# Turning attention probabilities on VectorE and through DRAM instead of on TensorE

## What was changed

VectorE transposes 32x32 blocks of the probabilities in place of job C; the result goes to DRAM and comes back with its partition groups exchanged, and one ScalarE copy puts it in the order that D reads. The normalised outputs of heads 0 to 2 go the same way in place of job E; head 3 keeps E. The sync engine issues the new transfers between the weight loads.

```diff
-YB_SPLIT = {20: (0, 1), 24: (2,), 26: (3,)}
+YB_SPLIT = {20: (0,), 22: (1,), 25: (2,), 26: (3,)}
+MOVED = HEADS - 1
...
-    ATT.setdefault(ATT0 + 3 * _h + 2, []).append(("C", _h))
 for _h in range(HEADS):
     ATT.setdefault(ATT0 + 3 * _h + 3, []).insert(0, ("D", _h))
-    ATT.setdefault(ATT0 + 3 * _h + 4, []).insert(0, ("E", _h))
+    if _h >= MOVED:
+        ATT.setdefault(ATT0 + 3 * _h + 4, []).insert(0, ("E", _h))
...
+IN_ORDER_AT = {ATT0 + 3 * _h + 3: _h for _h in range(HEADS)}
+TURN_AT = {ATT0 + 3 * _h + 6: _h for _h in range(HEADS)}
+OUT_AT = {ATT0 + 3 * _h + 8: _h for _h in range(MOVED)}
...
+        moved = s_sb[:, 0, :].rearrange("p (a t j) -> p t a j", a=4, j=32)
+        att_t = s_sb[:, 1, :].rearrange("p (t q) -> p t q", q=P)
...
+            def turn(h):
+                n = line.part * HEADS + h
+                sp.wait_ge(vector_done, line.at(f"turned{h}"))
+                sp.dma_start(att_dram[n % 2], s_sb[:, 1, :]).then_inc(att_out, 16)
+                sp.wait_ge(att_out, 16 * (n + 1))
+                for b in range(4):
+                    sp.dma_start(s_sb[32 * b:32 * b + 32, 0, :].rearrange("i (a f) -> i a f", a=4),
+                                 att_dram[n % 2].rearrange("(a i) f -> i a f", a=4)[:, :, 320 * b:320 * b + 320]
+                                 ).then_inc(att_in, 16)
+            def move_output(h):
+                n = line.part * MOVED + h
+                sp.wait_ge(vector_done, line.at(f"oturned{h}"))
+                sp.dma_start(o_dram[n % 2], tmp[:, 3, :]).then_inc(o_out, 16)
+                sp.wait_ge(o_out, 16 * (n + 1))
+                for b in range(4):
+                    sp.dma_start(q_sb[32 * b:32 * b + 32, h, :].rearrange("i (a f) -> i a f", a=4),
+                                 o_dram[n % 2].rearrange("(a i) f -> i a f", a=4)[:, :, P * b:P * b + P]
+                                 ).then_inc(o_in, 16)
             for g in range(2, TOTAL):
+                line.begin(g // NU)
+                if g % NU in TURN_AT:
+                    turn(TURN_AT[g % NU])
+                if g % NU in OUT_AT:
+                    move_output(OUT_AT[g % NU])
                 sp.wait_ge(gpsimd_done if tail_by_pool(g - 2) else vector_done, line.at(of_unit("tail", g - 2)))
                 sp.dma_start(raw[:, g % 2, :], units[g]).then_inc(weights_in[g % 2], 16)
...
+                    if h < MOVED:        # ScalarE, heads of the outputs
+                        act.wait_ge(o_in, 64 * (l * MOVED + h + 1))
+                        op(in_order(y_hd[:, h, :]), turned_rows(q_sb[:, h, :]), ACT.Identity, (f"yb_head{h}",),
+                           scale=col(l, "sub_g"))
...
                                 op(view, view, ACT.Tanh, (f"th_g{pos}_{j + i}",), (f"raw_g{pos}_{j + i}",),
                                    scale=0.5, bias=col(l, "gate_b", BRANCH_OF[pos] * KD + j + i))
+                            if k in IN_ORDER_AT:
+                                h = IN_ORDER_AT[k]
+                                act.wait_ge(att_in, 64 * (l * HEADS + h + 1))
+                                op(att_t.rearrange("p t (a j) -> p t a j", a=4), moved, labels=(f"att{h}",))
...
-                        elif job == "C":
-                            for (bank, c0), o, w in (((4, 0), 0, 512), ((5, 0), 512, 384), ((6, 0), 896, 384)):
-                                op(att_t[:, o:o + w], ps[:, bank, c0:c0 + w], labels=(f"att{h}",), needs=(f"C{h}",))
...
+                op(lambda: dve.transpose(s_sb[:, 1, :].rearrange("p (b t i) -> p t b i", b=4, i=32),
+                                         s_sb[:, 0, :].rearrange("p (t b i) -> p t b i", b=4, i=32)), f"turned{h}")
...
+                        if h < MOVED:
+                            if l * MOVED + h:
+                                dve.wait_ge(o_out, 16 * (l * MOVED + h))
+                            op(lambda: dve.transpose(tmp[:, 3, :].rearrange("p (b j t) -> p t b j", b=4, j=32),
+                                                     tmp[:, 2, :].rearrange("p (t b i) -> p t b i", b=4, i=32)),
+                               f"oturned{h}")
...
-                        tail(y_tl[:, h, :], q_sb[:, h, :], y_hd[:, h, :], f"yb_tail{h}", (f"yb_head{h}",))
+                        if h < MOVED:
+                            tail(in_order(y_tl[:, h, :]), turned_rows(q_sb[:, h, :]), in_order(y_hd[:, h, :]),
+                                 f"yb_tail{h}", (f"yb_head{h}",), col(l, "sub_g"))
+                        else:
+                            tail(y_tl[:, h, :], q_sb[:, h, :], y_hd[:, h, :], f"yb_tail{h}", (f"yb_head{h}",))
...
                     elif h:              # TensorE, part A
-                        pe.wait_ge(scalar_done, line.at(f"att{h - 1}"))
+                        pe.wait_ge(vector_done, line.at(f"sc_freeB_{h - 1}"))
...
-                elif job == "C":
-                    pe.wait_ge(vector_done, line.at(f"probs{h}"))
-                    for kb in range(TB):
-                        ...
-                            i = pe.transpose(ps[:, bank, c:c + P], s_sb[:, 0, s0:s0 + P], ident[:])
                 elif job == "D":
                     pe.wait_ge(scalar_done, line.at(f"att{h}"))
-                    pe.wait_ge(vector_done, line.at(f"ot{h - 1}" if h else "c_norm3"))
+                    pe.wait_ge(vector_done, line.at(f"o_raw{h - 1}" if h else "c_norm3"))
                     for qb in range(TB):
                         for kb in range(qb + 1):
-                            c = AO[kb] + P * (qb - kb)
-                            i = pe.matmul(misc[:, P * qb:P * qb + P], att_t[:, c:c + P], v_sb[:, kb, P * h:P * h + P],
+                            i = pe.matmul(misc[:, P * qb:P * qb + P], att_t[:, SO[qb] // P + kb], v_sb[:, kb, P * h:P * h + P],
                                           start=kb == 0, stop=kb == qb)
```

More of the change, by code:

```diff
@@ L254 @@
 YA_ROUNDED = CLN + 5
-AO = [0, 512, 896, 1152]
-AT_AT = [(4, 0), (5, 0), (6, 0), (6, 256)]
+IN_ORDER_AT = {ATT0 + 3 * _h + 3: _h for _h in range(HEADS)}
+TURN_AT = {ATT0 + 3 * _h + 6: _h for _h in range(HEADS)}
+OUT_AT = {ATT0 + 3 * _h + 8: _h for _h in range(MOVED)}
 C_IN, C_OUT = (0, 1, 4, 5), (2, 3, 0, 6)
@@ L387, in build @@
         s_sb = sb("s_sb", [P, 2, 1280])
-        att_t = s_sb[:, 1, :]
+        moved = s_sb[:, 0, :].rearrange("p (a t j) -> p t a j", a=4, j=32)
+        att_t = s_sb[:, 1, :].rearrange("p (t q) -> p t q", q=P)
         strip = s_sb[0:HEADS, 0, 0:NREL + 1]
@@ L433, in build @@
         wsbs_dram = nc.dram_tensor("wsbs_dram", (DEPTH, 2, P, S), F32).ap()
+        att_dram = nc.dram_tensor("att_dram", (2, P, 1280), F32).ap()
+        o_dram = nc.dram_tensor("o_dram", (2, P, S), F32).ap()
         resid_dram = nc.dram_tensor("resid_dram", (P, KD, S), F32).ap()
@@ L449, in build @@
             sem("wsbs_in"), sem("resid_out"), sem("resid_in"), sem("mem_in"))
+        att_in, att_out = sem("att_in"), sem("att_out")
+        o_in, o_out = sem("o_in"), sem("o_out")
         bias_in = [sem("bias_in0"), sem("bias_in1")]
@@ L458, in col, with turned_rows, in_order @@
             return pv_all[:, lay, c:c + n]
+        def turned_rows(view):
+            return view.rearrange("p (q t) -> p t q", t=TB)
+        def in_order(view):
+            return view.rearrange("p (t q) -> p t q", t=TB)
         def banks(e):
@@ L781, in heads_of_outputs @@
                         act.wait_ge(tensor_done, line.at("B3"))
-                    op(y_hd[:, h, :], q_sb[:, h, :], labels=(f"yb_head{h}",), needs=(f"ot{h}",))
+                    if h < MOVED:
[3 more added lines that the diff above has]
+                    else:
+                        op(y_hd[:, h, :], q_sb[:, h, :], labels=(f"yb_head{h}",), needs=(f"ot{h}",))
             for l in range(DEPTH):
@@ L1098, in scores @@
                     w = P * (qb + 1)
-                    free = (f"C{h - 1}", f"D{h - 1}") if h else ()
+                    free = (f"D{h - 1}",) if h else ()
                     op(lambda: dve.tensor_tensor_reduce(
@@ L1119, in combine @@
                     op(lambda: dve.scalar_tensor_tensor(s0, s1, rc[:, 4 + qb:5 + qb], s0, ALU.mult, ALU.add),
-                       f"probs{h}", independent=min(qb, 1))
+                       independent=min(qb, 1))
+                op(lambda: dve.transpose(s_sb[:, 1, :].rearrange("p (b t i) -> p t b i", b=4, i=32),
+                                         s_sb[:, 0, :].rearrange("p (t b i) -> p t b i", b=4, i=32)), f"turned{h}")
             def conv_taps(taps):
@@ L1743, in attention @@
                     line.done(i, f"{job}{h}")
-                elif job == "C":
-                    pe.wait_ge(vector_done, line.at(f"probs{h}"))
-                    for kb in range(TB):
[L1747 to L1750, removed]
-                            i = pe.transpose(ps[:, bank, c:c + P], s_sb[:, 0, s0:s0 + P], ident[:])
-                    line.done(i, f"C{h}")
                 elif job == "D":
                     pe.wait_ge(scalar_done, line.at(f"att{h}"))
```

(7 more changed lines are left out.)

## What the kernel has to compute

```python
def one_block(args):
    q_blk, blk = args                                  # 128 queries
    ...
    logits = jnp.einsum('bqhmd,bkhmd->bhmqk', q_blk, k).astype(f32) * scale + bias[None, :, None]
    logits = jnp.where(visible, logits, NEG_INF)
    p = jax.nn.softmax(logits, axis=-1)
    attn = p[:, :, 0] - lam * p[:, :, 1]
    return jnp.einsum('bhqk,bkhe->bqhe', attn.astype(v.dtype), v)
...
o = rms_norm(o, subln_g) * (1.0 - lambda_init)
return o.reshape(b, s, DIFF_D)                         # yb, then merged += gates[1] * (yb @ w_br[1])
```

## Baseline

| | before |
|---|---|
| median of 3 runs | 1756.15 us (1756.13 to 1756.55) |
| span of the profiled execution | 1754.5 us |
| TensorE matmul busy | 1746.8 us (100%) |
| TensorE weight load busy | 1454.1 us (83%) |
| VectorE busy | 1269.8 us (72%) |
| ScalarE busy | 744.8 us (42%) |
| GpSimd busy | 487.5 us (28%) |
| DMA moved | 185.97 MB, mean 106 GB/s |
| a weight load (1 MB), issue to landing | 4.8 us median |
| all of TensorE's waits | three rows: 1.1, 0.5 and 0.2 us |

### One profiled run, no edit

How to read it: one execution, slowest core, us unless ns; L and a number is a source line. 1 busy time by engine, 2 the same in 40 slices (tenths; PEclk the granted TensorE clock), 3 DMA queues, 4 the chain that set the end, 5 groups by cost and what they waited for, 6 DMA issues and landing times.

```text
span 1754.5 us, 21902 instructions
## 1 busy us (share of the span) xinstructions
PE 1746.8 (100%) x8231; PEld 1454.1 (83%) x8231; DVE 1269.8 (72%) x1688; ACT 744.8 (42%) x967; POOL 487.5 (28%) x204
## 2 busy tenths in 40 slices
PE   9999999999999999999999999999999999999998
PEld 7888888888888888888888888888888888888888
DVE  7998767573678777577779787665746797585585
ACT  4234654343564443343432345543445544343343
POOL 4453000103034244444133620010030333444440
PEclk9999999999999999999999999999999999999999
DMA  6532222322322332232231312223222223322321
GB/s 216 192 120 73 103 103 96 127 90 97 119 82 87 122 116 79 98 115 85 107 144 72 145 69 106 103 97 120 97 97 96 97 99 118 121 72 97 120 75 70
DMA packets 30698, 185.97 MB, mean 106 GB/s; under 512 B 3709, under 2 KB 6013, under 8 KB 10241
## 3 DMA queue, kind: packets, MB, share of 16 engines
q1 hardware_dynamic: 28380, 172.71, 27.4%
q0 software_dynamic: 1648, 11.54, 1.7%
q10 hardware_dynamic: 564, 0.33, 0.1%
HBM read 179.25 MB, written 7.68 MB: 107 GB/s over the span
## 4 chain that ended last, share of the span: by engine, by line
PE 96%; DVE 2%; issue 1%; ACT 1%; POOL 0%; DVEq 0%; POOLq 0%; ACTq 0%
PE ps L1640 28%; PE ps L1656 28%; PE ps L1641 28%; PE ps L1582 2%; PE ps L1576 2%; PE ps L1575 2%; PE ps L1739 1%; PE ps L1759 1%; DVE merged L1202 1%; DVE x_tl L985 1%; PE ps L1751 0%; PE ps L1670 0%; PE ps L1891 0%; PE ps L1884 0%; PE ps L1885 0%
## 5 line engine op out<-in xcount | busy, mean ns | idle before, releaser
L1640 PE MATMUL ps<-x_hd,w_hd 128*128 128x512 f32 x1568 | 612.8, 391 | 0.2
L1641 PE MATMUL ps<-x_tl,w_hd 128*128 128x512 f32 x1568 | 610.4, 389 | 0.0
L566 POOL TENSOR_TENSOR w_tl<-raw,w_hd 128x2048 fp32r<-128x2048 f32 x79 | 366.1, 4634 | 534.4 <-ACT w_hd L684 400.7
L684 ACT ACTIVATE w_hd<-raw 128x2048 fp32r<-128x2048 f32 (+2 forms) x159 | 298.2, 1876 | 324.8 <-PE ps L1641 240.3
L1656 PE MATMUL ps<-x_hd,w_tl 128*128 128x512 f32 x1568 | 373.4, 389 | 0.0
L1640 PEld LDWEIGHTS ps<-x_hd,w_hd 128*128 128x128 f32 x1568 | 294.4, 188 | 62.5 <-issue 0.8
L1656 PEld LDWEIGHTS ps<-x_hd,w_tl 128*128 128x128 f32 x1568 | 294.1, 188 | 61.0
L1641 PEld LDWEIGHTS ps<-x_tl,w_hd 128*128 128x128 f32 x1568 | 294.4, 188 | 60.3
L1640 PE MATMUL ps<-ring_hd,w_hd 128*128 128x512 f32 (+1 forms) x640 | 241.1, 381 | 0.0
L1641 PE MATMUL ps<-ring_tl,w_hd 128*128 128x512 f32 (+1 forms) x640 | 239.8, 379 | 0.0
L1347 DVE SCALAR_TENSOR_TENSOR merged<-merged 128x512 f32<-128x512 f32 x44 | 183.3, 4166 | 20.7 <-ACT merged L684 20.3
(11 more groups left out here) (227 smaller groups left out, 1646.1 us busy)
## 6 DMA issues: line engine op xcount, KB each, us to landing
raw<-units SPq DMA_DIRECT2D x154, 1024.0 KB, 4.8
bias_t<-bias_tiles POOLq DMA_DIRECT2D x8, 256.0 KB, 5.5
cg<-mem_t POOLq DMA_DIRECT2D x2, 1024.0 KB, 6.8
resid<-x_t POOLq DMA_DIRECT2D x1, 2048.0 KB, 8.2
resid_dram<-resid POOLq DMA_DIRECT2D x1, 2048.0 KB, 9.1
resid<-resid_dram POOLq DMA_DIRECT2D x1, 2048.0 KB, 8.8
out<-resid SPq DMA_DIRECT2D x7, 256.0 KB, 2.7
resid<-x_t SPq DMA_DIRECT2D x3, 512.0 KB, 9.0
```

The lines of the kernel that those rows point to most:

```text
L566: line.done(pool.tensor_tensor(w_tl[:, k % 2, :], raw[:, k % 2, :], w_hd[:, k % 2, :].bitcast(F32), ALU.subtract), of_unit("tail", g))
L684: line.done(act.activation(out, in_, func, **kw), *labels)
L1640: pe.matmul(dst, w_hd[:, slot, w], hd[:, src, :], start=kc == 0, stop=False)
L1641: i = pe.matmul(dst, w_hd[:, slot, w], tl[:, src, :], start=False, stop=False)
```

## A guess before measuring

TensorE was taken as the bound, busy 100% of the span. First heads lose 10.5 us, later groups give 8.4 us, about 2 us slower; with 2 us more allowed for the round trip, it predicted 1760 us, range 1750 to 1768.

## On the chip

The kernel needs nearly the same time, 0.25% more.

| | before | changed |
|---|---|---|
| median | 1756.26 us (1756.03 to 1756.55, 9 runs) | 1760.77 us (1759.65 to 1761.88, 9 runs) |
| ratio | | 1.0025, 95% interval 1.0016 to 1.0035 |
| span of the profiled execution | 1754.5 us | 1760.1 us |
| granted TensorE clock, mean | 0.999 | 0.995 |

The changed kernel is 4.5 us slower. Its profiled execution was the slowest of its nine, 1.1 us above their median, so the spans differ by 5.6 us.

What follows compares the result with a forecast made beforehand.

Steps and rivals of the forecast that it cites:

- TensorE bounds the kernel, so what leaves its stream pays in full: TensorE, busy 100% of the span: every us leaving its stream is worth a us, every new wait costs one.
- Ten transposes cost 1.0 us, four 0.4 us: Transposes leaving TensorE: ten per head, eight times, save 8 us; four per moved output, six times, save 2.4 us.
- The sum: Total TensorE time the removed groups of ten and four transposes were to save: 10.4 us.
- The first head's D waits because the ordering copy stands behind the gate's tanh: First head, both layers: D starts near 208.5 instead of 203.09, and 1075.7 instead of 1070.61; 10.5 us lost.
- The later heads lose 2 us to the round trip through DRAM: Later heads' D: the round trip, estimated 8 to 10 us, ends close to it; 2 us more allowed.
- the number: Forecast time of the whole changed kernel: 1760 us, range 1750 to 1768.
- the direction: Whole kernel: about 2 us slower on balance; chance of slower by over 0.2% 0.44, within 0.2% 0.33, faster 0.23.

## Review

### Why the prediction was right, and which of its terms were not

Main cause of the measured outcome: in each layer the first head's product of probabilities and values (job D, 20 matmuls) waits for a ScalarE copy that stands late in ScalarE's stream, 5.75 and 5.33 us, and the matmuls behind the wait then run at half clock, which costs another 2.85 and 2.97 us. That is 16.9 us against 11.3 us saved (9.3 us measured with the first head alone put back, and two more groups of ten transposes at 1.0 us), and 5.6 us is what the two profiled spans differ by. The waits eat up the saving, and the lower clock behind them is what is lost on top. With the first head alone turned by TensorE again the kernel took 1747.17 us instead of 1760.77; with only that copy moved earlier, 1748.66 us.

- **TensorE bounds the kernel, so what leaves its stream pays in full: right.** With the first head back on TensorE, what was left of the change gained 9.27 us for six groups of ten transposes and six of four.
- **Ten transposes cost 1.0 us, four 0.4 us: the second was small.** At 1.0 us each the six groups of ten give 6.0 us of the 9.27, which leaves 0.55 us for a group of four. The trace of the kernel before agrees: such a group starts at 217.83 and the work behind it at 218.36, 0.53 us. Four transposes cost more than four tenths of ten; a fixed part per group would explain it, which no run tested. The sum had 0.9 us too little (10.4 us where 11.3 us were saved).
- **The first head's D waits because the ordering copy stands behind the gate's tanh, and VectorE and ScalarE are late there: right, slightly too large.** The forecast added VectorE's new transpose (1.94 us) and the copy (1.5 us) to the end of the tanh. D came 4.7 us later than before in layer one (207.78 against 203.09), where 5.4 was forecast, and in layer two 4.4 us on top of the 2.9 us that layer one had left behind, where 5.1 was forecast (the terms of that forecast add up to 5.3 and 4.9). The transpose took 1.51 us instead of the 1.94 borrowed from another operation of as many elements, the copy 1.27 instead of 1.5. The place of the copy was shown to be the cause: with it moved out from behind the tanh, and the transposes and the round trip unchanged, D waited for nothing.
- **The later heads lose 2 us to the round trip through DRAM: wrong, they lose nothing.** With the copy moved earlier, where it waits for the trip alone, a trip took 8.1 and 8.8 us from the store's issue to the copy, within the estimated 8 to 10. In the changed kernel TensorE has no wait at a later head's D, and the second head's copy was done 1.3 us before it.
- **What the prediction left out: the clock after the wait.** It priced a wait as its length. The 20 matmuls of D took 4.64 us after the wait instead of 2.39, at a granted clock of 0.50, the level of 1.2 GHz, which had set in while TensorE was still idle. With the wait filled by matmuls whose results nobody reads, D took 2.50 us, the clock stayed at 1.00, and the median fell by 4.25 us although D started no earlier.
- **So the number was met with errors that cancel.** The clock cost 5.8 us more than nothing; the first heads' delay was 1.4 us less than forecast, the later heads' 2 us less, the saving 0.9 us more. Together the spans moved by 5.6 us where about 4 was forecast; that 1760.77 us fell so close to 1760 is luck. So is the direction in part: the two waits alone, 11.1 us, are about what was saved, 11.3 us, and with the waits kept and the clock held up by filling matmuls the kernel took 1756.52 us, the time of the kernel before (1756.44). What made the changed kernel slower was the term that the prediction left out.

The Trainium skill bears on two of these points. On the page "TensorE: Matmul & The Clock Gate", in "Part 1: The HAM clock gate (the "warmup" mystery)", the Trainium skill says that the array's clock is gated down after an idle stretch and comes back with activity; the trace agrees, with 0.50 granted behind the second layer's wait of 5.33 us and 1.00 before it. On the page "VectorE: DVE Perf Modes", the Trainium skill says in "The three transpose paths" that VectorE only transposes 32x32 blocks, and in "Rules for kernel authors" it advises TensorE for a 128x128 transpose where PSUM will do as its destination; no run here times that page's own case. In this kernel the blocks went through DRAM to become whole, 8.1 to 8.8 us of latency to save 1.0 us of TensorE per head, and that paid wherever the latency was hidden.

### What to carry to other kernels

Work taken off the bounding engine pays only if its replacement arrives before that engine gets there: look, for each instance by itself, at where in each in-order stream the new link stands and what runs late just ahead of it. Here three heads of four had room and the first had none, and leaving that one alone turned a loss of 4.5 us into a gain of 9.3. Price a new wait of TensorE by its length and by a slower clock behind it, which at waits of 5.3 to 5.8 us added half as much again here.

### What the runs showed of the hardware that was not expected

- After idle stretches of 5.75 and 5.33 us TensorE ran at a granted clock of 0.50 until just before the next products, which came 6.58 and 6.71 us after it had started again; that cost 2.85 and 2.97 us. Behind the idle stretches of 1.5 us that came with the copy moved earlier, the granted clock stayed at 1.00.
- VectorE's transpose of 128x1280 f32 took 1.51 us in this trace, less than the 1.94 us of the four operations on as many elements just before it; a transpose of 128x512 with a strided output took 1.13 us (median).
